# Loads ahead of the attention in another order: bias rows and first mask piece, first key columns, other masks, other values

## The chip, the cores and the metric

One of the eight cores of one Trainium2 chip runs the whole program. A core has five engines that run side by side and meet only at semaphores: TensorE (PE, matrix products; its weight loads are shown apart as PEld), VectorE (DVE), ScalarE (ACT), GpSimd (POOL) and SyncE (SP), which here does nothing but issue DMA transfers, one after the other, on one hardware queue. The metric is the device time of one launch in microseconds. Three runs of the kernel before took 882.78, 884.32 and 884.75 us, median 884.32 us.

## The reference

One encoder layer over 1024 tokens of 1024 channels, in float32:

```
xn = RMS(x);  q, k, v, u = split(xn @ w_in)          # 512 channels each
o_a = neighbourhood_attention(q, k, v, rpb)          # 8 heads of 64 channels
o_f = Re(DFT2 over positions and group channels)(u), then a linear map per group
h   = x + concat[RMS(o_a), RMS(o_f)] @ w_out
h   = h + MoE(RMS(h))                                # top-1 of 4 groups, top-2 of its 8 experts
out = RMS(h)
```

The tokens form a grid of 16 rows and 64 columns. In the attention each query sees a window of 8 rows by 16 columns, moved inward at the grid's edges, and a learned bias per head and relative position is added to the score before the softmax:

```
s = einsum('bchd,bicjhd->bhcij', q_row, k_win) * scale
s = s + rpb[:, dr, dc]
p = softmax(s over the window)
o = einsum('bhcij,bicjhd->bchd', p, v_win)
```

## The kernel before

The program is written out by hand, engine by engine; no scheduler reorders anything, and what sets the order is the order of the lines in each engine's block and the semaphores. It runs in stages: normalisation and transposition of x, the projection (lines 1281 to 1301), the Fourier branch (lines 1303 to 1349), the attention (lines 1352 to 1416), the output projection, the router, and the experts, which take about half of the span.

**The Fourier branch** follows the projection on TensorE. Its second half runs over four chunks of 128 channels: TensorE makes two products per chunk (`positions`, L1336 and L1338), ScalarE copies one of them (L641) and squares the finished chunk before (L635), and VectorE adds and subtracts them into yT (L869, L871, L872) and sums squares (L861).

**The attention** works on 8 query tiles of 8 rows by 16 columns (128 queries); `QT` lists them, first the four column positions b of the upper half (a = 0), then those of the lower half. Query tile q needs 12 rows by 32 columns of keys, 384 in all. A step m is one head of one tile, m = 8 q + head, 64 steps. For a step, POOL makes bm = mask - bias (L1166, a 128x384 tile; three buffers, so it is at most three steps ahead of VectorE), TensorE makes the scores (L1359), VectorE adds bm to them and takes the minimum (L879, `score`), ScalarE makes the exponentials (L683), TensorE transposes them (L1367), ScalarE or VectorE copies them out of PSUM in turn (L674, L886), and TensorE multiplies with the values (L1384). TensorE issues the scores of steps 0 and 1 after the last Fourier product, those of steps 2 and 3 a little later, so that the first scores lie in PSUM before anything else of the attention is there.

Between the first steps lies a rest of the Fourier branch: the last chunk's squares (ScalarE L635, VectorE L861), their sum over channels on TensorE (L1413, 16 small products after the values of step 2), a copy by VectorE (L912) and an inverse root on POOL (L1124, L1128) between the bm of steps 6 and 7.

**What the attention loads.** All of it goes through SP's queue, in the order of SP's lines. The values are first stored to a DRAM tensor (v_rows, L442, 16 stores, four semaphores v_stored) and loaded back gathered by window columns into vk: 16 slots of 512 channels, slot 4 g + b holding rows 4 g to 4 g + 3 of the 32 columns that start at COL_BASE[b] = 0, 8, 24 or 32. One load (L455) fills 32 partitions of two slots, those of b = 0 and 3 or those of b = 1 and 2; there are 32. The bias rows (bias_g, L459) are 8 loads of 16 partitions by 3768 numbers each, all read from one padded copy of rpb in DRAM, shifted by one number from partition to partition. The mask (L460) is one load of 128 x 3072 numbers, 384 for each of the 8 query tiles. vk, bias_g and the mask lie where the projection's operands were, and SP waits for the projection's end (proj_done) ahead of them. The bias and mask loads count on one semaphore, bias_in, and POOL waits for all nine of them before its first bm; TensorE waits for all 32 vk loads (vk_in) before the values of step 0. After them SP waits for f_rs, the inverse root above, before it loads w_out.

Of the kernel before, what the change touches and what calls it, by code (L numbers as in the profile page):

```python
# [18 lines left out]
GRID_W, ROWS = 64, 16  # L19
HEADS, DH = 8, 64  # L20
WIN_H, WIN_W = 8, 16
DM = 512
NC = DM // P
QR, QC = 8, 16
KR, KC = 12, 32
NK = KR * KC
COL_BASE = (0, 8, 24, 32)
# [72 lines left out]
def build(nc, io, out):  # L100
# [6 lines left out]
    v_dram = nc.dram_tensor("v_rows", (T, DM), f32).ap()  # L107
# [17 lines left out]
    def at(name, kb, shape, dtype=f32):  # L125

        return nc.alloc_sbuf_tensor_at(name, shape, dtype, offset=BASE + int(kb * 32) * 32)

    def sem(name):
        return ctx.enter_context(nc.semaphore(name))  # L130

    with ctx:
# [44 lines left out]
        vk = at("vk", 4, [P, 16, DM])  # L177
        bias_g = at("bias_g", 100, [P, G_LEN])
        mask = at("mask", 116, [P, 8, NK])
# [82 lines left out]
        w_loaded = [sem(f"w_loaded{i}") for i in range(2)]  # L262
# [6 lines left out]
            sem(n) for n in ("w_gained", "w_hi_set", "w_lo_set", "proj_done", "evac_act", "evac_dve"))  # L269
        v_stored = [sem(f"v_stored{i}") for i in range(4)]  # L270
        vk_in, rpb_mid, bias_in = (sem(n) for n in ("vk_in", "rpb_mid", "bias_in"))
        f1_done, f1_act, f1_dve, f2_done, f2_tmp, f2_dve, f_mid, f_mid_set, y_squared, y_summed, f_moved, f_rs = (
            sem(n) for n in ("f1_done", "f1_act", "f1_dve", "f2_done", "f2_tmp", "f2_dve", "f_mid", "f_mid_set", "y_squared", "y_summed", "f_moved", "f_rs"))
        bm_set, s_done, s_shift, p_set, p_tr, pT_act, pT_dve, pv_done = (
# [38 lines left out]
        for w, (kind, _) in enumerate(CHUNKS):  # L313
            if kind == "v":
                GROUPS += [(w, kind, None, t) for t in range(NT)]
            elif w == 0:
                GROUPS += [(w, kind, s, half) for half in (0, 1) for s in range(2)]
            else:
                GROUPS += [(w, kind, s, half) for s in range(2) for half in (1, 0)]
        CHUNK_END = [sum(x[0] <= w for x in GROUPS) for w in range(len(CHUNKS))]  # L320
        BY_ACT = [g for g, (_, kind, _, half) in enumerate(GROUPS) if kind in "qk" or (kind == "u" and half == 1)]
        BY_DVE = [g for g in range(len(GROUPS)) if g not in BY_ACT]

# [29 lines left out]
        def wait_pT(eng, m):  # L353

            eng.wait_ge(pT_dve if m % 2 else pT_act, m // 2 + 1)
# [55 lines left out]
        def _(sp):  # L411
            sp.dma_start(small[:], io["c_small"]).then_inc(consts_in, 16)
            sp.dma_start(slot_c[:], io["c_slots"]).then_inc(slotc_in, 16)
            for t in range(NT):
# [4 lines left out]
                if t == 0:  # L419
                    for k, name in ((0, "norm_mix"), (8, "g_attn_out"), (12, "g_four_out"), (16, "b_four")):  # L420
                        src = io[name].rearrange("o (k p) -> (o k) p", p=P)
# [16 lines left out]
            for w in (6, 7):  # L438
                for t in range(NT):
                    g = 24 + v_at  # L440
# [1 line left out]
                    sp.dma_start(v_dram[t * P:(t + 1) * P, 256 * (w - 6):256 * (w - 5)], v_out[:, v_at % 4, :])\  # L442
                      .then_inc(v_stored[v_at % 4], 16)
                    v_at += 1
            for i in range(4):
                sp.wait_ge(v_stored[i], 64)
            sp.wait_ge(proj_done, len(GROUPS))
            for g in range(4):
                for j in range(4):
                    for lo_b, hi_b in ((0, 3), (1, 2)):  # L450
                        row = (4 * g + j) * GRID_W + COL_BASE[lo_b]
                        gap = COL_BASE[hi_b] - COL_BASE[lo_b]
                        src = bass.AP(v_dram.tensor, row * DM, [[DM, KC], [gap * DM, 2], [1, DM]])
                        dst = vk[32 * j:32 * j + 32, 4 * g + lo_b:4 * g + hi_b + 1:hi_b - lo_b, :]
                        sp.dma_start(dst, src).then_inc(vk_in, 16)  # L455
            sp.wait_ge(rpb_mid, 48)
            for i in range(QR):
                src = bass.AP(rpb_dram, RPB_PAD + Z0 - RPB_C * i - (QC - 1), [[1, QC], [1, G_LEN]])
                sp.dma_start(bias_g[QC * i:QC * i + QC, :], src).then_inc(bias_in, 16)  # L459
            sp.dma_start(mask[:].rearrange("p a b -> p (a b)"), io["c_mask"]).then_inc(bias_in, 16)  # L460

            sp.wait_ge(f_rs, 1)
            def load_wo(i):
# [654 lines left out]
        def _(pool):  # L1118
            rms_count = [0]

            def rms(ss, ready, value, done, n):

                pool.wait_ge(ready, value)
                pool.tensor_scalar(ss, ss, 1.0 / n, EPS, ALU.mult, ALU.add).then_inc(rms_mid, 1)  # L1124
                rms_count[0] += 1
                pool.wait_ge(rms_mid, rms_count[0])
                e = half_neg[:, 0:1] if ss.shape[1] == 1 else half_neg[:, 0:1].broadcast_to(list(ss.shape))
                pool.tensor_tensor(ss, ss, e, ALU.pow).then_inc(done, 1)  # L1128
# [24 lines left out]
            def gain_wo(i):  # L1153
                n, c = i // KD, i % KD
                pool.wait_ge(wo_loaded[i % 3], 16 * (i // 3 + 1))
                pool.tensor_scalar(wo_raw[:, i % 3, :], wo_raw[:, i % 3, :], g_merged[:, c:c + 1], None, ALU.mult).then_inc(wo_gained, 1)

            pool.wait_ge(bias_in, 16 * (QR + 1))
            for m in range(M):
                q, hd = m // HEADS, m % HEADS  # L1160
                a, b = QT[q]
                if m >= 3:
                    pool.wait_ge(s_shift, m - 2)
                z = hd * RPB_R * RPB_C + (RPB_R // 2 - 4 * a) * RPB_C + (COL_BASE[b] - QC * b) + RPB_C // 2 - Z0
                view = bass.AP(bias_g, z, [[G_LEN, P], [RPB_C, KR], [1, KC]])
                pool.tensor_tensor(bm[:, m % 3, :].rearrange("p (r w) -> p r w", w=KC), mask[:, q, :].rearrange("p (r w) -> p r w", w=KC),  # L1166
                                   view, ALU.subtract).then_inc(bm_set, 1)
                if m == 6:
                    rms(ss_f[:], f_moved, 1, f_rs, DM)
                if q and hd == 6:  # L1170
                    rms(ss_o[:, q - 1:q], o_sq, q, o_rs, DM)
                if m >= 12 and m % 6 == 0 and (m - 12) // 6 < KD:
                    gain_wo((m - 12) // 6)
# [79 lines left out]
        def _(pe):  # L1253
# [48 lines left out]
            for i in range(8):  # L1302
# [3 lines left out]
                src = ((u_ee, u_even), (u_oe, u_odd))[odd][r // 2]  # L1306
# [63 lines left out]
            def values(m):  # L1370
                q, hd = m // HEADS, m % HEADS
                a, b = QT[q]
                if m == 0:
                    pe.wait_ge(vk_in, 16 * 32)
                if q == 1 and hd == 0:
                    pe.wait_ge(f_moved, 1)
                if q >= 2 and hd == 0:
                    pe.wait_ge(oT_set, q - 1)
                wait_pT(pe, m)


                part = slice(hd * DH, min((hd + 2) * DH, DM))
                for j in range(3):
                    last = pe.matmul(bank[5 + q % 2][:, part], pT[:, m % 2, j * P:(j + 1) * P],  # L1384
                                     vk[:, 4 * (a + j) + b, part], start=(j == 0), stop=(j == 2))
                last.then_inc(pv_done, 1)
# [80 lines left out]
            for t in range(NT + 1):  # L1467
                dst = bank[7][:, t * NF:(t + 1) * NF]
# [80 lines left out]
```

## Time and profile before

| | |
|---|---|
| three runs | 882.78, 884.32, 884.75 us; median 884.32 us |
| the profiled execution | 881.42 us, of which 879.5 us are its span |
| TensorE busy | 775.6 us, 88% of the span |
| VectorE, ScalarE, GpSimd busy | 471.3 us, 342.7 us, 311.6 us |
| the chain that ended last | PE 81%, DVE 6%, DMA 5% |

The span runs from the first to the last instruction; the 1.92 us between it and the execution's time lie around it. The chain is followed back from the last instruction, at each step to what released it; a piece that stands in it was waited for. Times in the rows are microseconds from the span's start.

### The profile page before, as it was taken

How to read it: one execution, taken by the hardware profiler on the slowest of the kernel's cores; microseconds unless marked ns; L12 is line 12 of the kernel's file. 1: busy time of each engine (PE TensorE's matmuls, PEld its weight loads, DVE VectorE, ACT ScalarE, POOL GpSimd, SP SyncE). 2: the span in 40 equal slices, each digit the busy share in tenths (PEclk: the TensorE clock that was granted, in tenths of full speed). 3: DMA queues.
4: the chain of work that ended last, by engine and by line, in shares of the span. 5: the costliest groups of instructions: out<-in, count | busy, mean ns of one | idle time of the engine just before them, and what ended most of it. 6: DMA issues, size and time to landing. Idle time of an engine off the chain costs nothing.

```text
span 879.5 us, 11013 instructions
## 1 busy us (share of the span) xinstructions
PE 775.6 (88%) x3945; PEld 601.2 (68%) x3945; DVE 471.3 (54%) x653; ACT 342.7 (39%) x539; POOL 311.6 (35%) x297
## 2 busy tenths in 40 slices
PE   4999999999979999999994499999999999999500
PEld 3787888999657777788884366667776677766300
DVE  5562111111246565644436657777677677777177
ACT  6411111101147677611212255545555545554032
POOL 4521110000047876221001324445444444443146
PEclk9999999999889999999996599999999999999955
DMA  9311110015920011026317459999999889993195
GB/s 330 125 49 48 48 48 1 31 42 140 171 90 25 25 37 52 33 103 223 149 72 320 174 198 355 370 361 361 372 364 373 345 351 360 363 374 146 43 386 210
DMA packets 46250, 168.71 MB, mean 192 GB/s; under 512 B 11350, under 2 KB 21755, under 8 KB 37628
## 3 DMA queue, kind: packets, MB, share of 16 engines
q1 hardware_dynamic: 36988, 151.31, 47.5%
q0 software_dynamic: 9216, 16.80, 5.2%
q8 instruction: 27, 0.44, 0.2%
q14 instruction: 19, 0.16, 0.1%
HBM read 157.32 MB, written 27.54 MB: 210 GB/s over the span
## 4 chain that ended last, share of the span: by engine, by line
PE 81%; DVE 6%; DMA 5%; issue 3%; SPq 2%; ACT 2%; POOL 1%; POOLq 0%; ACTq 0%; DVEq 0%
PE bank L359 17%; PE bank L361 17%; PE bank L360 17%; PE bank L1524 13%; PE bank L1384 5%; PE bank L1486 3%; PE bank L1367 3%; DMA mask<-c_mask 2%; PE bank L1359 2%; SPq L455 2%; PE bank L1453 1%; DVE fin L1106 1%; DMA y_pair<-y_rows 1%; PE bank L1509 1%; PE bank L1445 1%
## 5 line engine op out<-in xcount | busy, mean ns | idle before, releaser
L1061 DVE TENSOR_TENSOR gu_lo<-gu_raw,gu_hi 128x2048 fp32r<-128x2048 f32 x64 | 146.2, 2287 | 53.2 <-ACT gu_hi L731 53.2
L731 ACT ACTIVATE gu_hi<-gu_raw 128x2048 fp32r<-128x2048 f32 x64 | 122.3, 1914 | 0.0
L359 PE MATMUL bank<-gu_hi,xgT_hi 128*128 128x512 f32 x256 | 116.4, 455 | 4.0 <-DVE xgT_lo L1067 4.0
L1524 PE MATMUL bank<-dn_raw,hidT 128*128 128x512 f32 x256 | 115.2, 593 | 1.3 <-DVE y_sb L1075 1.3
L1166 POOL TENSOR_TENSOR bm<-mask,bias_g 128x384 f32<-128x384 f32 x64 | 57.7, 927 | 132.5 <-DMA mask<-c_mask 118.1
L361 PE MATMUL bank<-gu_hi,xgT_lo 128*128 128x512 f32 x256 | 102.3, 400 | 0.0
L360 PE MATMUL bank<-gu_lo,xgT_hi 128*128 128x512 f32 x256 | 102.1, 399 | 0.0
L1214 POOL TENSOR_TENSOR idx_y<-slot_all,zero_i 128x1 uint32<-128x1 uint32 x32 | 59.2, 1849 | 83.7 <-DVE y_sb L1075 83.7
L1524 PEld LDWEIGHTS bank<-dn_raw,hidT 128*128 128x128 f32 x256 | 46.2, 190 | 47.5 <-issue 47.4
L359 PE MATMUL bank<-xT_hi,w_hi 128*128 128x512 f32 x192 | 75.3, 392 | 1.5 <-DVE w_lo L795 1.5
L361 PE MATMUL bank<-xT_hi,w_lo 128*128 128x512 f32 x192 | 74.7, 389 | 0.0
L360 PE MATMUL bank<-xT_lo,w_hi 128*128 128x512 f32 x192 | 74.7, 389 | 0.0
L359 PEld LDWEIGHTS bank<-gu_hi,xgT_hi 128*128 128x128 f32 x256 | 49.1, 192 | 20.5 <-issue 7.2
L795 DVE TENSOR_TENSOR w_lo<-w_raw,w_hi 128x2048 fp32r<-128x2048 f32 x8 | 18.3, 2290 | 80.4 <-ACT w_hi L581 80.4
L360 PEld LDWEIGHTS bank<-gu_lo,xgT_hi 128*128 128x128 f32 x256 | 49.1, 192 | 16.0 <-issue 7.2
L361 PEld LDWEIGHTS bank<-gu_hi,xgT_lo 128*128 128x128 f32 x256 | 49.0, 192 | 10.9
L1384 PE MATMUL bank<-vk,pT 128*128 128x128 f32 (+1 forms) x384 | 54.6, 279 | 0.0
L879 DVE CUSTOM_DVE_ANT_0 s_sb<-bank,bm 128x384 f32<-128x384 f32 x64 | 35.3, 555 | 33.9 <-ACT p_sb L683 12.8
L765 ACT ACTIVATE hidT<-bank 128x256 f32<-128x256 f32 x32 | 12.3, 386 | 104.9 <-PE bank L1509 104.9
L1132 POOL TENSOR_TENSOR w_raw<-w_raw,cols 128x2048 f32<-128x2048 f32 x7 | 25.8, 3682 | 77.3 <-DMA w_raw<-w_in 77.3
L359 PE MATMUL bank<-wo_hi,mT_hi 128*128 128x512 f32 x128 | 50.6, 395 | 1.9 <-DVE mT_lo L922 1.9
L361 PE MATMUL bank<-wo_hi,mT_lo 128*128 128x512 f32 x128 | 50.0, 390 | 0.0
(203 smaller groups left out, 1515.9 us busy)
## 6 DMA issues: line engine op xcount, KB each, us to landing
gu_raw<-w_gu SPq DMA_DIRECT2D x32, 2048.0 KB, 14.7
dn_raw<-w_dn SPq DMA_DIRECT2D x32, 1024.0 KB, 9.1
w_raw<-w_in SPq DMA_DIRECT2D x8, 1024.0 KB, 5.2
y_pair<-y_rows SPq DMA_DIRECT2D x8, 1024.0 KB, 13.7
x_in<-x SPq DMA_DIRECT2D x8, 512.0 KB, 8.5
vk<-v_rows SPq DMA_DIRECT2D x32, 128.0 KB, 4.5
wo_raw<-w_out SPq DMA_DIRECT2D x16, 256.0 KB, 2.6
x_res<-x SPq DMA_DIRECT2D x16, 256.0 KB, 3.5
```

Source lines behind the costliest of these rows:

```text
L359: pe.matmul(dst, hi, rhi, start=first, stop=False)
L360: pe.matmul(dst, hi, rlo, start=False, stop=False)
L361: return pe.matmul(dst, lo, rhi, start=False, stop=last)
L731: act.activation(gu_hi[h_at][:, 4 * j:4 * j + 4, :], gu_raw[r][:, 4 * j:4 * j + 4, :], ACT.Copy).then_inc(gu_hi_set, 1)
L879: dve.tensor_tensor_reduce(out=s_sb[:, m % 2, :], in0=S_BANKS[m % 4][:, 0:NK], in1=bm[:, m % 3, :], scale=1.0, scalar=3e38, op0=ALU.add, o ...
L1061: dve.tensor_tensor(gu_lo[r][:, 4 * j:4 * j + 4, :], gu_raw[r][:, 4 * j:4 * j + 4, :], gu_hi[h_at][:, 4 * j:4 * j + 4, :].bitcast(f32), AL ...
L1166: pool.tensor_tensor(bm[:, m % 3, :].rearrange("p (r w) -> p r w", w=KC), mask[:, q, :].rearrange("p (r w) -> p r w", w=KC), view, ALU.sub ...
L1214: pool.tensor_tensor(idx_y[:, p2, :], slot_all[:, e2, 1:2], zero_i[:], ALU.add).then_inc(idxy_set, 1)
L1367: last = pe.transpose(bank[3 + m % 2][:, j * P:(j + 1) * P], p_sb[:, m % 2, j * P:(j + 1) * P], ident)
L1384: last = pe.matmul(bank[5 + q % 2][:, part], pT[:, m % 2, j * P:(j + 1) * P], vk[:, 4 * (a + j) + b, part], start=(j == 0), stop=(j == 2))
L1486: last = pe.transpose(bank[2 + d // 4][:, d % 4 * P:(d % 4 + 1) * P], xg[:, p1, d * P:(d + 1) * P], ident)
L1524: last = pe.matmul(bank[5 + half][:, :], hidT[:, c, :], dn_raw[rp][:, c, cols_], start=(c == 0), stop=(c == 1))
```

## The change

SP issues the loads ahead of the attention in another order, in smaller pieces of the mask, and its two groups of waits move with them. Two semaphores of the projection's weight loads, which have reached 64 by then, are used again under new names (mask_rest, vk_rest). SP issues 42 loads where it issued 41, since the mask is cut in two. POOL waits for the nine first loads as before (8 bias rows and now the first query tile's mask alone), and for the other masks at step 8. TensorE waits at step 0 for the 12 loads that hold b = 0 and 3 of rows 0 to 11, and at step 8 for the 20 others.

```diff
+        mask_rest, vk_rest = w_loaded
+        W_LOADS = 16 * 4
...
-            for i in range(4):
-                sp.wait_ge(v_stored[i], 64)
             sp.wait_ge(proj_done, len(GROUPS))
-            for g in range(4):
-                for j in range(4):
-                    for lo_b, hi_b in ((0, 3), (1, 2)):
-                        row = (4 * g + j) * GRID_W + COL_BASE[lo_b]
-                        gap = COL_BASE[hi_b] - COL_BASE[lo_b]
-                        src = bass.AP(v_dram.tensor, row * DM, [[DM, KC], [gap * DM, 2], [1, DM]])
-                        dst = vk[32 * j:32 * j + 32, 4 * g + lo_b:4 * g + hi_b + 1:hi_b - lo_b, :]
-                        sp.dma_start(dst, src).then_inc(vk_in, 16)
             sp.wait_ge(rpb_mid, 48)
             for i in range(QR):
                 src = bass.AP(rpb_dram, RPB_PAD + Z0 - RPB_C * i - (QC - 1), [[1, QC], [1, G_LEN]])
                 sp.dma_start(bias_g[QC * i:QC * i + QC, :], src).then_inc(bias_in, 16)
-            sp.dma_start(mask[:].rearrange("p a b -> p (a b)"), io["c_mask"]).then_inc(bias_in, 16)
+            mask_rows = io["c_mask"].rearrange("p (a b) -> p a b", b=NK)
+            sp.dma_start(mask[:, 0, :], mask_rows[:, 0, :]).then_inc(bias_in, 16)
+            for i in range(4):
+                sp.wait_ge(v_stored[i], 64)
+
+            def load_vk(g, lo_b, hi_b, which):
+                for j in range(4):
...
+                    sp.dma_start(dst, src).then_inc(which, 16)
+
+            for g in range(3):
+                load_vk(g, 0, 3, vk_in)
+            sp.dma_start(mask[:, 1:, :], mask_rows[:, 1:, :]).then_inc(mask_rest, 16)
+            for g in range(3):
+                load_vk(g, 1, 2, vk_rest)
+            load_vk(3, 0, 3, vk_rest)
+            load_vk(3, 1, 2, vk_rest)
...
+                if m == HEADS:
+                    pool.wait_ge(mask_rest, W_LOADS + 16)
...
-                    pe.wait_ge(vk_in, 16 * 32)
+                    pe.wait_ge(vk_in, 16 * 12)
+                if m == HEADS:
+                    pe.wait_ge(vk_rest, W_LOADS + 16 * 20)
```

On SP, between the stores of the values and the loads of w_out, stands before (the waits of an instruction are in brackets):

```order
L442 DMA v_rows<-v_out 128x256 [waits evac_dve] x16
L455 DMA vk<-v_rows 32x2x512 [waits v_stored3,v_stored2,proj_done,v_stored1,v_stored0]
L455 DMA vk<-v_rows 32x2x512 x31
L459 DMA bias_g<-rpb_padded 16x3768 [waits rpb_mid]
L459 DMA bias_g<-rpb_padded 16x3768 x7
L460 DMA mask<-c_mask 128x3072
L467 DMA wo_raw<-w_out 128x512 [waits f_rs]
```

and in the changed kernel, where the lines below the change have other numbers:

```order
L444 DMA v_rows<-v_out 128x256 [waits evac_dve] x16
L451 DMA bias_g<-rpb_padded 16x3768 [waits rpb_mid,proj_done]
L451 DMA bias_g<-rpb_padded 16x3768 x7
L453 DMA mask<-c_mask 128x384
L463 DMA vk<-v_rows 32x2x512 [waits v_stored2,v_stored3,v_stored1,v_stored0]
L463 DMA vk<-v_rows 32x2x512 x11
L467 DMA mask<-c_mask 128x2688
L463 DMA vk<-v_rows 32x2x512 x20
L478 DMA wo_raw<-w_out 128x512 [waits f_rs]
```

The bias rows have moved from behind the 32 vk loads to ahead of them, the wait for the stored values from ahead of everything to behind the first mask piece, and most of the mask to behind the first 12 vk loads.

On POOL, from the last weight chunk of the projection to the bm of step 13, stands before:

```order
L1132 TENSOR_TENSOR w_raw<-w_raw,cols 128x2048 [waits w_loaded1]
L1166 TENSOR_TENSOR bm<-mask,bias_g 128x384 [waits bias_in]
L1166 TENSOR_TENSOR bm<-mask,bias_g 128x384 x2
L1166 TENSOR_TENSOR bm<-mask,bias_g 128x384 [waits s_shift] x4
L1124 TENSOR_SCALAR ss_f<-ss_f 128x8 [waits f_moved]
L1128 TENSOR_TENSOR ss_f<-ss_f,half_neg 128x8 [waits rms_mid]
L1166 TENSOR_TENSOR bm<-mask,bias_g 128x384 [waits s_shift] x6
```

and in the changed kernel:

```order
L1143 TENSOR_TENSOR w_raw<-w_raw,cols 128x2048 [waits w_loaded1]
L1179 TENSOR_TENSOR bm<-mask,bias_g 128x384 [waits bias_in]
L1179 TENSOR_TENSOR bm<-mask,bias_g 128x384 x2
L1179 TENSOR_TENSOR bm<-mask,bias_g 128x384 [waits s_shift] x4
L1135 TENSOR_SCALAR ss_f<-ss_f 128x8 [waits f_moved]
L1139 TENSOR_TENSOR ss_f<-ss_f,half_neg 128x8 [waits rms_mid]
L1179 TENSOR_TENSOR bm<-mask,bias_g 128x384 [waits s_shift]
L1179 TENSOR_TENSOR bm<-mask,bias_g 128x384 [waits s_shift,w_loaded0]
L1179 TENSOR_TENSOR bm<-mask,bias_g 128x384 [waits s_shift] x4
```

Nothing moves on POOL; the bm of step 8 has got a second wait, for the other masks, under the semaphore's old name w_loaded0.

## Rows read from the trace of the kernel before

**Rows 1.** Chain of waits, 195 to 262 us: start, us, what.

```profile
205.48 0.44 DVE v_out L848
205.94 1.68 DMA v_rows<-v_out
207.77 0.33 SPq L455
...
223.74 0.42 SPq L459
...
227.44 20.14 DMA mask<-c_mask
247.65 0.94 POOL bm L1166
248.73 0.56 DVE s_sb L879
...
250.18 1.68 PE bank L1367 x6
```

**Rows 2.** Timeline of VectorE, then TensorE: start, us, instruction [idle before, releaser].

```profile
245.17 0.42 DVE L872 TENSOR_TENSOR yT<-y_tmp,bank 128x256 f32<-128x256 f32 x1
248.73 0.56 DVE L879 CUSTOM_DVE_ANT_0 s_sb<-bank,bm 128x384 f32<-128x384 f32 x1 [3.14 <-POOL bm L1166]
249.60 0.56 DVE L879 CUSTOM_DVE_ANT_0 s_sb<-bank,bm 128x384 f32<-128x384 f32 x1 [0.30 <-POOL bm L1166]
...
243.68 1.56 PE L1359 MATMUL bank<-kT,qT 64*128 64x384 f32 x8
250.18 1.68 PE L1367 MATMUL bank<-small,p_sb 128*128 128x128 f32 x6 [4.94 <-ACT p_sb L683]
```

**Rows 3.** DMA issues, 200 to 262 us: KB each, median us to landing.

```profile
vk<-v_rows SPq DMA_DIRECT2D x32, 128.0 KB, 4.5
bias_g<-rpb_padded SPq DMA_DIRECT2D x8, 235.5 KB, 12.4
mask<-c_mask SPq DMA_DIRECT2D x1, 1536.0 KB, 20.1
```

**Rows 4.** Stretches: length, busy per engine, granted clock, DMA share, GB/s.

```profile
208.50:227.00 18.50, 17.78 (x94) 14.55 (x93) 2.93 (x5) 2.72 (x5) 0.00 (x0) 0.74 1.03 223
227.50:241.50 14.00, 14.00 (x56) 9.28 (x55) 5.19 (x10) 3.33 (x5) 0.00 (x0) 1.00 1.03 140
241.50:246.00 4.50, 3.74 (x18) 2.08 (x16) 2.48 (x4) 1.57 (x2) 0.00 (x0) 1.00 0.82 309
```

**Rows 5.** Timeline of TensorE and POOL, first steps, with what needs the later loads.

```profile
251.73 1.62 PE L1384 MATMUL bank<-vk,pT 128*128 128x128 f32 x6
253.28 1.65 PE L1359 MATMUL bank<-kT,qT 64*128 64x384 f32 x4
...
267.13 0.83 PE L1384 MATMUL bank<-vk,pT 128*128 128x128 f32 x6
...
260.95 5.34 POOL L1166 TENSOR_TENSOR bm<-mask,bias_g 128x384 f32<-128x384 f32 x6
```

**Rows 6.** Timeline of ScalarE and VectorE in the first steps.

```profile
250.72 0.19 ACT L683 ACTIVATION_READ_ACCUMULATOR p_sb<-s_sb,s_min 128x1 f32 x1
251.09 0.49 ACT L674 ACTIVATE pT<-bank 128x384 f32<-128x384 f32 x1 [0.18 <-PE bank L1367]
...
252.56 1.49 DVE L861 TENSOR_TENSOR y_sq<-y_sq 128x1024 f32<-128x1024 f32 x1 [1.53 <-ACT y_sq L635]
```

**Rows 7.** Stretches as in rows 4: two at the lower clock.

```profile
214.50:215.00 0.50, 0.00 (x0) 0.00 (x0) 0.00 (x0) 0.50 (x1) 0.00 (x0) 1.00 1.13 217
...
217.40:227.50 10.10, 10.10 (x27) 7.41 (x26) 0.17 (x1) 0.69 (x1) 0.00 (x0) 0.50 1.14 232
248.10:254.90 6.80, 4.72 (x17) 2.90 (x17) 4.04 (x10) 3.78 (x9) 5.16 (x7) 0.50 0.01 2
255.00:261.00 6.00, 6.00 (x49) 5.25 (x50) 2.19 (x9) 2.81 (x9) 2.40 (x4) 1.00 0.00 0
```

More of the change, by code:

```diff
@@ L459, in _ @@
                 sp.dma_start(bias_g[QC * i:QC * i + QC, :], src).then_inc(bias_in, 16)
-            sp.dma_start(mask[:].rearrange("p a b -> p (a b)"), io["c_mask"]).then_inc(bias_in, 16)
+            mask_rows = io["c_mask"].rearrange("p (a b) -> p a b", b=NK)
[4 more added lines that the diff above has]
+                for j in range(4):
+                    row = (4 * g + j) * GRID_W + COL_BASE[lo_b]
+                    gap = COL_BASE[hi_b] - COL_BASE[lo_b]
+                    src = bass.AP(v_dram.tensor, row * DM, [[DM, KC], [gap * DM, 2], [1, DM]])
+                    dst = vk[32 * j:32 * j + 32, 4 * g + lo_b:4 * g + hi_b + 1:hi_b - lo_b, :]
+                    sp.dma_start(dst, src).then_inc(which, 16)
[6 more added lines that the diff above has]
+            load_vk(3, 1, 2, vk_rest)
             sp.wait_ge(f_rs, 1)
```

## The prediction

> **What bounds the kernel now.** I read the chain of waits first. It is TensorE's for 81% of the span; the one long piece that is not lies ahead of the attention [rows 1]: from the last store of the values (205.94) through the issuing of 32 vk loads (207.77 to 223.7) and 8 bias loads (to 227.4) to the landing of the mask, 20.14 us after its issue, and on to POOL's first bm at 247.65. The reader is to see that 41.7 us of chain hang on SP and its queue, while TensorE, VectorE and ScalarE do the Fourier branch beside it. What the wait costs is therefore not 20 or 40 us but what is left over once the Fourier work is done. That I read on the timeline of the engines that wait [rows 2]: VectorE ends its last Fourier instruction at 245.17 + 0.42 = 245.59 and idles 3.14 us until POOL's bm lets it start the first score at 248.73. TensorE ends its first four scores at 245.24 and idles 4.94 us until 250.18; by the chain this follows VectorE's start at 248.73 by 1.45 us of score and exponential. So 3.14 us is the wait itself.
>
> **The change part by part.**
>
> *Bias rows and first mask ahead of the values.* POOL's first bm needs 8 bias loads and now a mask of 384 numbers a row (196.6 kB) instead of 3072. SP can issue the bias once its last store is out (205.94 + about 0.3) and the projection is over, which it was before VectorE's last copy at 205.48 [rows 1]: about 206.3. Eight bias issues took 227.44 - 223.74 = 3.70 us, the mask's one more of these, 0.46: all out by 210.5. The bytes: 8 x 235.5 KB = 1.93 MB [rows 3]. In the stretch in which the bias moved, the queue ran at 140 GB/s; while the vk loads moved, at 223 [rows 4]. At 140 the bias is in 13.8 us after about 207.5, at 221.3, the mask piece under 1 us later. POOL's three bm of 0.94 us are then done by about 225.2, and VectorE wants the first at 245.59: 20 us to spare. For the bias to be late its rate would have to be under 52 GB/s (1.93 MB in 37 us).
>
> *The wait for the stored values moved behind them.* The stores had landed at 207.6 [rows 1]; SP comes to this wait at 210.5, so it costs nothing.
>
> *First key columns.* 12 loads of 128 KB, issued by about 216.5 (12 of 32 in 223.74 - 207.77 = 15.97 us), 1.57 MB at 223 GB/s: landed by about 229.5. The values of step 0 stand at 251.73 [rows 5], in the changed kernel 3 to 4 us earlier: 18 us to spare.
>
> *Other masks, and POOL's new wait at step 8.* 1.38 MB at the 309 GB/s of the stretch in which the mask moved [rows 4]: 4.5 us, landed by about 234. Of the six bm from 260.95 on [rows 5] the first is step 7's and step 8's begins near 261.9, some 3.5 us earlier after the change: 24 us to spare. Were it late, VectorE's scores and all behind them would wait.
>
> *Other values, and TensorE's new wait at step 8.* 20 loads, 2.62 MB at 223 GB/s, 11.8 us: landed near 246, where the queue fell silent before too, since the bytes are the same. Step 8's values stand at 267.13 [rows 5], after the change near 263.6: 17 us to spare. Behind this wait the whole of TensorE would be queued. The two extra semaphore waits and the one more load cost nothing that a row shows; SP next has to wait for f_rs anyway.
>
> *What is late next.* With bm there, VectorE starts score 0 at 245.59, right behind its Fourier work: **3.14 us earlier**. Nothing is gained past this, as VectorE, and the Fourier chain of TensorE and ScalarE ahead of it, are untouched.
>
> *What the start of the attention gives beside it.* Two things. POOL no longer makes its bm one by one ahead of VectorE (0.30 us of waiting before score 1 [rows 2]). And TensorE's idle time shrinks from 4.94 to about 1.8 us. Before, the granted clock fell to 0.50 at 248.1, in that idle time, and came back at 254.9, so TensorE worked from 250.18 to 254.9 at the 1.2 GHz level [rows 7]. At that level 0.91 us passed from the first transposes at 250.18 to ScalarE's copy of them at 251.09, and that copy waited 0.18 us for them behind the exponential that ended at 250.91 [rows 1, 6]. If the clock stays at 2.4 GHz, I estimate from the 0.91 us that 0.6 us are left of them, and the copy follows the exponential, which itself can come some 0.15 us earlier. That is 0.32 us on the path to the squares, VectorE's sum at 252.56 and score 3, and about 0.1 us more at the values of step 1. The products between (values 1.62, scores 1.65 us [rows 5]) take twice their later time but stand beside VectorE's 1.49 us sum and its wait of 1.53 us [rows 6], which end last. So a clock that stays up gives 0.4 us here, one that falls as before gives nothing; from above, were all of the 4.7 us of TensorE at the lower clock on the path, it would give 2.3 us. I take 0.4, as rows 6 show what ends last.
>
> The rows on the clock cut both ways: at 248.1 it fell in a gap of 4.94 us; at 217.4 it fell although TensorE had idled for under 1 us (the empty half microsecond from 214.5) and then worked on products of one column, and stayed down for 10.1 us [rows 7]. The Trainium skill ("TensorE: Matmul & The Clock Gate", section on HAM oscillation) says that long idle gaps of TensorE bring the slow clock back and that work without such gaps stays at the fast one. By that rule the shorter gap keeps the clock and the sum is 3.5 us; by the fall at 217.4, which needed no long gap, the lower clock can come all the same, and the sum is 3.1 us or, if it comes later than before, less. The first rival below is that case.
>
> *The sum.* 3.14 + 0.4 = **3.5 us**, against the profiled execution: 881.42 - 3.5 = 877.9 us (span 876.0). All later loads are released by semaphores of the work itself (w_out by f_rs, the experts by the output projection), so the whole rest moves up as one piece. That execution is 2.9 us under the median of the three runs; against the median, 884.32 - 3.5 = **880.8 us**.
>
> **The rivals.**
>
> *The lower clock comes later and lies on TensorE's own work.* Before, its 6.8 us covered the idle end and the steps that VectorE bounds; past step 3 TensorE bounds the attention (6.00 of 6.00 us busy from 255 [rows 7]). If a stretch of 6.8 us begins some 3 us later relative to the work, about 3 us of it fall on TensorE's path and cost half of that: the gain shrinks to about 1.6 us, **882.7 us**. For it: the fall at 217.4. Against it: the gap is 1.8 us, and steps 0 to 3 keep TensorE busy more than half of the time. Chance 0.14.
>
> *Slower: the lower clock as in the Fourier branch.* If it holds for 10.1 us as it did from 217.4, and all of it lies on the steps that TensorE bounds, it costs 5.05 us against 3.14 gained: **886.2 us**. It decides from 6.3 us of TensorE's path at the lower clock on. Against it: the columns of those products are long, unlike those ahead of 217.4. Chance 0.04.
>
> *Nothing gained: the first loads don't land first.* The mask piece of 4.5 us of bytes took 20.14 us because it was behind the others. If the queue shares its rate between all loads in flight instead of serving them in order, bias and first mask land when the queue falls silent, at 246 to 247.6 as now: **884.3 us**. Against it: vk loads landed 4.5 us after issue (median) while bias and mask, issued behind them, took 12.4 and 20.1 [rows 3], which is service in order. Chance 0.04.
>
> *More gained.* TensorE's products of the first steps were on the path after all, and the clock stays up: 3.14 + 2.3 = 5.4 us, **878.9 us**. Chance 0.08.
>
> **How the numbers follow.** My forecast, 880.8 us, has chance 0.70; with the scatter of the three runs (882.78 to 884.75) its own range is 879.3 to 882.2. The range with the rivals goes from 878.4 (the last rival, with half a microsecond of scatter) to 883.6 (the first rival with as much scatter on the other side); what is left out is the slower case, most of the one without gain, and the tails, under 2 in 10. A measurement of this kernel can tell 0.2%, 1.77 us, from no change. Faster by more than that: nearly all of the forecast (0.67), the last rival (0.08) and some of the first (0.08), 0.83. Slower: 0.04. Between: 0.13.
>
> **What would show it.** Right: POOL's first bm starts near 222 us, 25 us ahead of now; VectorE's first score starts with no idle time behind its last Fourier instruction, at about 245.6; TensorE's gap ahead of the first transposes is near 1.8 us; neither POOL nor TensorE shows a wait on a DMA at step 8. The clock's place after 245 decides between 3.1, 3.5 and less. Wrong: a first score still released by POOL's bm, a wait on vk or the mask at step 0 or 8, or a lower clock past the first four steps.

## The result and the profile after

The changed kernel took 877.82 us (median of 6 runs, 876.03 to 880.55), the kernel before in the same comparison 882.87 us (6 runs, 881.12 to 884.75). The ratio is 0.9943 with a 95% interval of 0.992 to 0.9966: it is faster by about 5 us, between 3.0 and 7.1 us. The profiled execution took 878.14 us (span 876.3 us), 3.28 us less than that of before. So the direction and the order of size came as forecast, and the interval of the gain still holds the 3.5 us of the sum, but the time lies 0.6 us under the range (878.4 to 883.6) and 3 us under the forecast of 880.8.

The page of after shows the wait gone from the chain: the mask, 20 us of [rows 1], is no longer among its lines, and POOL waits for the mask 95.7 us instead of 118.1, the time since its last work in the projection.

```profile
PE bank L361 17%; PE bank L362 17%; PE bank L363 17%; PE bank L1539 13%; PE bank L1399 4%; PE bank L1501 3%; PE bank L1380 3%; PE bank L1372 2%; PE bank L1349 2%; PE bank L1468 1%; DVE fin L1117 1%; DMA y_pair<-y_rows 1%; DMA x_in<-x 1%; PE bank L1322 1%; ACT p_sb L694 1%
...
L1179 POOL TENSOR_TENSOR bm<-mask,bias_g 128x384 f32<-128x384 f32 x64 | 57.8, 928 | 128.4 <-DMA mask<-c_mask 95.7
```

The timelines of POOL, VectorE and TensorE in the changed kernel answer to [rows 2]:

```profile
226.28 2.68 POOL L1179 TENSOR_TENSOR bm<-mask,bias_g 128x384 f32<-128x384 f32 x3 [95.69 <-DMA mask<-c_mask]
...
246.08 0.41 DVE L883 TENSOR_TENSOR yT<-y_tmp,bank 128x256 f32<-128x256 f32 x1
246.41 0.55 DVE L890 CUSTOM_DVE_ANT_0 s_sb<-bank,bm 128x384 f32<-128x384 f32 x1
246.89 0.55 DVE L890 CUSTOM_DVE_ANT_0 s_sb<-bank,bm 128x384 f32<-128x384 f32 x1
...
249.88 1.23 DVE L872 TENSOR_TENSOR y_sq<-y_sq 128x1024 f32<-128x1024 f32 x1 [1.43 <-ACT y_sq L646]
...
247.85 1.06 PE L1380 MATMUL bank<-small,p_sb 128*128 128x128 f32 x6 [1.70 <-ACT p_sb L694]
249.04 0.91 PE L1399 MATMUL bank<-vk,pT 128*128 128x128 f32 x6
...
253.87 1.84 PE L1428 MATMUL bank<-ones_col,y_sq 128*128 128x1 f32 x16
```

The first score starts with no idle time behind the last Fourier instruction; bm has been there for 19 us. TensorE's gap is 1.70 us instead of 4.94, and no wait on a DMA stands ahead of the first values. In this execution the first product of the Fourier branch starts 1.0 us later than in that of before (206.27, 205.28), so the 3.2 us between the spans are 3.14 us of wait, 0.73 us of the first steps (below) and 0.3 us of small differences, less 1.0 us from ahead of the change.

The loads themselves took longer than I had them, without harm. DMA issues of the same stretch as [rows 3], and two stretches with the columns of [rows 4]:

```profile
vk<-v_rows SPq DMA_DIRECT2D x32, 128.0 KB, 15.9
bias_g<-rpb_padded SPq DMA_DIRECT2D x8, 235.5 KB, 9.7
mask<-c_mask SPq DMA_DIRECT2D x1, 1344.0 KB, 21.6
...
mask<-c_mask SPq DMA_DIRECT2D x1, 192.0 KB, 15.2
...
217.80:227.90 10.10, 10.10 (x29) 7.76 (x29) 0.17 (x1) 0.69 (x1) 1.61 (x2) 0.50 0.94 143
247.85:254.65 6.80, 5.83 (x42) 4.50 (x42) 3.21 (x8) 4.17 (x11) 2.83 (x4) 1.00 0.01 5
```

The first mask piece landed 15.2 us after its issue at 211.0, near 226 (I had 222), the rest of the mask 21.6 us after 217.5, near 239 (I had 234). The Fourier branch has its 10.1 us at the 1.2 GHz level as before [rows 7]; the first steps of the attention run at 2.4 GHz here.

### The profile page after: what moved, and what is told of

The parts are those of the page before. It is cut to its first block, busy times and chain, and to the rows that moved or that the text cites. A ratio compares the mean times of both kernels' runs of the same rounds, so it can differ in the third digit from the quotient of the medians.

```text
span 876.3 us, 11016 instructions
## 1 busy us (share of the span) xinstructions
PE 773.5 (88%) x3945; PEld 599.8 (68%) x3945; DVE 470.9 (54%) x653; ACT 342.1 (39%) x539; POOL 311.4 (36%) x297
## 4 chain that ended last, share of the span: by engine, by line
PE 84%; DVE 6%; DMA 4%; issue 3%; ACT 2%; SPq 1%; POOL 0%; POOLq 0%; ACTq 0%; DVEq 0%
PE bank L361 17%; PE bank L362 17%; PE bank L363 17%; PE bank L1539 13%; PE bank L1399 4%; PE bank L1501 3%; PE bank L1380 3%; PE bank L1372 2%; PE bank L1349 2%; PE bank L1468 1%; DVE fin L1117 1%; DMA y_pair<-y_rows 1%; DMA x_in<-x 1%; PE bank L1322 1%; ACT p_sb L694 1%
## 5 line engine op out<-in xcount | busy, mean ns | idle before, releaser
L1179 POOL TENSOR_TENSOR bm<-mask,bias_g 128x384 f32<-128x384 f32 x64 | 57.8, 928 | 128.4 <-DMA mask<-c_mask 95.7
## 6 DMA issues: line engine op xcount, KB each, us to landing
vk<-v_rows SPq DMA_DIRECT2D x32, 128.0 KB, 15.9
```

## The experiments

The theory of the prediction (A) was a wait of 3.14 us and 0.4 us of the first steps; the expectations below, written after the result, give A about 0.8 us for the first steps, as the profile after had shown. Against it stood that the whole 5 us are real and come from somewhere else (B), that TensorE's clock is the main part (C), and that the cut of the loads and the two later waits matter as well (D).

**The changed kernel again.**

> The changed kernel as it is, timed again. Theory A (the change takes away the wait for bias and mask ahead of the first score, 3.14 us, and some 0.8 us in the first steps behind it): 3.5 to 4.2 us under the kernel before, ratio about 0.9955. Rival B (the 5.05 us between the medians are all real, and 1 us or more comes from somewhere else, as other traffic or another place of the lower clock): 5 us or more under it, ratio 0.9943 or lower.

Measured: 877.55 us against 883.17 (30 runs of before), ratio 0.9944 (0.9925 to 0.9963). So the gain is near 5 us again. This interval (3.3 to 6.6 us) too holds the prediction's 3.5 us at its edge: that the sum is too small is likely by both comparisons together, not shown by either alone. In its profile the Fourier branch was 1.5 us shorter than in the first profile of the changed kernel, as the lower clock in it lasted 6.6 us instead of 10.1 us:

```profile
220.00:226.60 6.60, 6.60 (x16) 4.56 (x17) 0.17 (x1) 0.69 (x1) 0.00 (x0) 0.50 0.93 117
```

That raised the question that [rows 2] can't answer: how long is the wait in another execution of the kernel before?

**The kernel before again, twice.**

> The kernel before, unchanged, one more profiled execution. Theory E (the wait ahead of the first score is the difference of two chains that each vary from execution to execution): the wait is another one than 3.14 us, anything from 3 to 6 us, longer where the lower clock in the Fourier branch lasted less than 10.1 us or the mask landed later than 42.3 us after the branch's start. Rival F (it is fixed): 3.0 to 3.3 us again.

> The kernel before once more, for the same question: theory E 3 to 6 us ahead of the first score, rival F 3.0 to 3.3 us.

Measured: 882.91 and 883.15 us, one run each. VectorE's and POOL's timelines of the first with its stretch at the lower clock, then the timelines of the second:

```profile
244.42 0.42 DVE L872 TENSOR_TENSOR yT<-y_tmp,bank 128x256 f32<-128x256 f32 x1
250.52 0.56 DVE L879 CUSTOM_DVE_ANT_0 s_sb<-bank,bm 128x384 f32<-128x384 f32 x1 [5.68 <-POOL bm L1166]
...
249.44 5.32 POOL L1166 TENSOR_TENSOR bm<-mask,bias_g 128x384 f32<-128x384 f32 x6 [118.97 <-DMA mask<-c_mask]
...
219.40:226.10 6.70, 6.70 (x15) 4.50 (x16) 0.17 (x1) 0.69 (x1) 0.00 (x0) 0.50 1.08 219
```

```profile
246.30 0.41 DVE L872 TENSOR_TENSOR yT<-y_tmp,bank 128x256 f32<-128x256 f32 x1
250.50 0.56 DVE L879 CUSTOM_DVE_ANT_0 s_sb<-bank,bm 128x384 f32<-128x384 f32 x1 [3.78 <-POOL bm L1166]
...
249.42 5.32 POOL L1166 TENSOR_TENSOR bm<-mask,bias_g 128x384 f32<-128x384 f32 x6 [118.78 <-DMA mask<-c_mask]
```

The same program waits 3.14, 3.78 or 5.68 us for the mask. The scores start at 250.5 in both of these executions, but in the first the branch is done 1.9 us earlier: its lower clock lasted 6.7 us, in the second 10.2 us. The loads vary as well: counted from the first product of the Fourier branch (205.28, 206.09 and 206.41 us), POOL's first bm starts after 42.4, 43.4 and 43.0 us, while the branch is done after 40.3, 38.8 and 40.3 us. The wait is the difference of two chains that do not vary together, and the execution that the prediction had read joins the earliest bm to a long branch.

**The Fourier branch made shorter, in both kernels.** The 12 one-column products of the branch's middle position, one block ahead of the first chunk, go in four pieces between the products of the first two chunks. VectorE's use of them moves behind the second chunk, and ScalarE's squares of the first chunk behind its copy of the third. TensorE's part of the edit:

```diff
-            for c in range(NC):
+            def middle(c):
                 col = slice(c * P, (c + 1) * P)
...
                 positions(bank[2 * (c % 2)], a_even, 0, col)
                 pe.wait_ge(f1_dve, 4)
+                if c < 2:
+                    middle(2 * c)
...
                 positions(bank[2 * (c % 2) + 1], b_odd, 1, col)
+                if c < 2:
+                    middle(2 * c + 1)
```

> The kernel before with the 12 one-column products of the Fourier branch (the middle position, L1326 and L1327) no longer in one block ahead of the first chunk but in four pieces between the products of the first two chunks; VectorE's and ScalarE's use of them moves with them. If the lower clock in the Fourier branch comes from that block, it goes, and the branch takes 35 to 37 us instead of 40.3. Theory E (the change is worth the difference of two chains, the loads' and the Fourier branch's, and the second varies with the clock): the mask still lands 42 to 44 us after the branch's start, the wait ahead of the first score grows from 3.14 to 6 to 8 us, and the time stays within 1 us of the kernel before. Rival F (the gain is a fixed 3.1 to 4 us): the time falls by what the branch is shorter, 3 us or more.

> The changed kernel with the same four pieces. Theory E: with the loads out of the way the shorter Fourier branch goes straight into the time: 3 to 5 us under the changed kernel, 7 to 10 us under the kernel before. Rival F: no further than the changed kernel plus what the kernel before gains by the same edit. If the lower clock stays where it is, both times are those of the kernels without the edit.

Measured: the kernel before with this edit 883.77 us, ratio 1.0005 (0.9987 to 1.0023); the changed kernel with it 873.96 us, ratio 0.9897 (0.9863 to 0.9931). VectorE's timeline and one or two stretches, the kernel before with the edit first, then the changed one with it:

```profile
240.62 0.42 DVE L871 TENSOR_TENSOR yT<-y_tmp,bank 128x256 f32<-128x256 f32 x1
250.00 0.56 DVE L881 CUSTOM_DVE_ANT_0 s_sb<-bank,bm 128x384 f32<-128x384 f32 x1 [8.97 <-POOL bm L1168]
...
218.00:228.00 10.00, 10.00 (x49) 7.53 (x47) 1.35 (x3) 1.37 (x2) 0.00 (x0) 1.00 1.16 234
241.00:251.40 10.40, 0.00 (x0) 0.00 (x0) 1.13 (x5) 0.71 (x2) 2.47 (x3) 0.73 0.50 156
```

```profile
240.55 0.41 DVE L882 TENSOR_TENSOR yT<-y_tmp,bank 128x256 f32<-128x256 f32 x1
240.88 0.55 DVE L892 CUSTOM_DVE_ANT_0 s_sb<-bank,bm 128x384 f32<-128x384 f32 x1
...
218.00:228.00 10.00, 10.00 (x49) 7.47 (x47) 1.35 (x3) 1.37 (x2) 2.54 (x3) 1.00 0.97 156
```

In both the clock stays at 1.00 through the branch, which ends 4.8 us earlier after its start than in the profile of before; half of the 10.1 us at the lower clock would be 5.05 us, so the clock is enough to explain it. In the kernel before, all of it goes into the wait (8.97 us, 1.0 us of it from a later first bm), and the time stays; in the changed kernel the first score follows the branch, and these four runs are shorter. Over the profiled executions the contrast is plain. In the kernel before, with this edit or without, a branch of 35.5, 38.8, 40.3 and 40.3 us went with 882.83, 882.91, 883.15 and 881.42 us. In the changed kernel, with this edit or without, 35.5, 38.7, 40.2 and 43.5 us (the last from the next run) went with 871.77, 876.79, 878.14 and 881.36 us. That is what the change did: it took the loads off the path, and left the Fourier branch there alone.

**That kernel once more**, since four runs are few.

> The changed kernel with the Fourier branch's one-column products in four pieces, timed again. Theory E: no lower clock in the branch, the first score right behind its last yT, which ends 35.5 us after the branch's start; 8.5 to 10 us under the kernel before, ratio 0.989 to 0.9905. Rival F (the four runs before were a good draw): 6 us or less under it.

Measured: 877.28 us, 8 runs from 872.05 to 881.65, ratio 0.9932 (0.9902 to 0.9962). The first score again starts right behind the branch, but the forecast of the clock fell. In the profiled execution, 881.36 us, the lower clock came later and lasted 17 us:

```profile
224.50:241.50 17.00, 17.00 (x43) 11.92 (x41) 2.19 (x5) 3.26 (x4) 2.68 (x3) 0.50 1.06 264
```

Rival F holds for these eight runs. The lower clock stood in the branch in all ten profiled executions without this edit and in one of four with it, so the edit seems to make it rarer, but it is not gone; whether it beats the changed kernel (877.55 and 877.82 us) for good stays open. All 12 runs of it have the median 875.8.

**The order alone.** Bias rows and the whole mask go ahead of the 32 loads of values, nothing is cut, and TensorE waits for all values at step 0 as before:

```diff
+            sp.wait_ge(proj_done, len(GROUPS))
+            sp.wait_ge(rpb_mid, 48)
+            for i in range(QR):
...
+            sp.dma_start(mask[:].rearrange("p a b -> p (a b)"), io["c_mask"]).then_inc(bias_in, 16)
             for i in range(4):
                 sp.wait_ge(v_stored[i], 64)
-            sp.wait_ge(proj_done, len(GROUPS))
             for g in range(4):
...
-            sp.wait_ge(rpb_mid, 48)
-            for i in range(QR):
...
-            sp.dma_start(mask[:].rearrange("p a b -> p (a b)"), io["c_mask"]).then_inc(bias_in, 16)
```

> The kernel before with the bias rows and the whole mask issued ahead of the 32 loads of values; nothing is cut, and the waits stay (all nine, all 32). Theory A: bias and mask land near 227 us, all values near 247, the values of step 0 are wanted at 249: the same as the changed kernel within 0.5 us, first score right behind the last Fourier instruction. Rival D (the cut and the two later waits are part of the gain): TensorE waits for the last values at step 0, and up to 2 us of the gain are gone.

Measured: 881.82 us, ratio 0.9984 (0.9968 to 1.0). Theory A missed; D holds, but some 3.5 us of the gain are gone where it had up to 2. TensorE's timeline and one stretch:

```profile
247.66 1.06 PE L1367 MATMUL bank<-small,p_sb 128*128 128x128 f32 x6 [1.70 <-ACT p_sb L683]
249.84 1.65 PE L1384 MATMUL bank<-vk,pT 128*128 128x128 f32 x6 [1.13 <-DMA vk<-v_rows]
...
248.80:255.40 6.60, 5.55 (x21) 4.25 (x22) 2.74 (x6) 3.23 (x8) 1.66 (x2) 0.50 0.01 4
```

The scores start right behind the branch, but the last values land at 249.8 where I had 247, and TensorE waits 1.13 us for them. The clock falls, and the first steps, up to the sums of squares on TensorE (L1413), take 10.05 us instead of 7.46 (246.22 to 256.27). Which part of this is the lower clock's and which the wait's, one profile doesn't tell; 1.13 us is the wait.

**The cut of the mask alone.** The order of values, bias and mask stays; the first query tile's piece goes ahead of the rest, and POOL waits for the rest at step 8:

```diff
-            sp.dma_start(mask[:].rearrange("p a b -> p (a b)"), io["c_mask"]).then_inc(bias_in, 16)
+            mask_rows = io["c_mask"].rearrange("p (a b) -> p a b", b=NK)
+            sp.dma_start(mask[:, 0, :], mask_rows[:, 0, :]).then_inc(bias_in, 16)
+            sp.dma_start(mask[:, 1:, :], mask_rows[:, 1:, :]).then_inc(w_loaded[0], 16)
```

> The kernel before with the mask cut in two, the first query tile's piece right behind the bias rows and the rest behind it, POOL's wait for the rest at step 8; the order of values, bias and mask stays. Theory A: bias lands by 242 to 244, the small piece within 1 us of it, the first bm is there at about 245 to 246, so VectorE starts the first score at 245.6 to 246.5: 2.5 to 4 us under the kernel before. Rival D (the bias rows must come first): first score near 248, under 1 us gained.

Measured: 880.29 us, ratio 0.9965 (0.9949 to 0.9982), some 3 us, as theory A had it, though the first score starts 1 us later than A had it, behind a branch that itself began later (207.22). POOL's and VectorE's timelines:

```profile
246.14 5.35 POOL L1170 TENSOR_TENSOR bm<-mask,bias_g 128x384 f32<-128x384 f32 x6 [114.61 <-DMA mask<-c_mask]
...
247.14 0.41 DVE L874 TENSOR_TENSOR yT<-y_tmp,bank 128x256 f32<-128x256 f32 x1
247.47 0.55 DVE L881 CUSTOM_DVE_ANT_0 s_sb<-bank,bm 128x384 f32<-128x384 f32 x1
```

The bm is there 0.4 us before it is wanted, 39.9 us after the branch's start; behind a branch of 38.8 us it would be 1.1 us late. The first steps take 8.07 us here where the changed kernel took 7.46. In the changed kernel the early bias rows leave room for both, but no run shows that they make up the other 2 us of its gain.

**The first mask piece last.** The changed kernel with this one load behind all values:

```diff
-            sp.dma_start(mask[:, 0, :], mask_rows[:, 0, :]).then_inc(bias_in, 16)
...
             load_vk(3, 1, 2, vk_rest)
+            sp.dma_start(mask[:, 0, :], mask_rows[:, 0, :]).then_inc(bias_in, 16)
```

> The changed kernel with one line moved: the first query tile's mask, 192 KB, is issued behind all the values instead of behind the bias rows. Theory A (only the landing of bias and first mask against the end of the Fourier branch counts): the piece lands when the queue falls silent, near 248 to 250, so VectorE idles 2 to 5 us ahead of the first score as in the kernel before, and the gain is gone, though all other loads are where the changed kernel has them. Rival B (the gain comes from the other order of the traffic as such): the first score stays late, but the time stays 2 us or more under the kernel before.

Measured: 883.16 us, one run, beside a median of 883.21 for before. VectorE's timeline:

```profile
244.60 0.41 DVE L883 TENSOR_TENSOR yT<-y_tmp,bank 128x256 f32<-128x256 f32 x1
250.21 0.56 DVE L890 CUSTOM_DVE_ANT_0 s_sb<-bank,bm 128x384 f32<-128x384 f32 x1 [5.20 <-POOL bm L1179]
```

192 KB in the wrong place bring the whole wait back, and with it the time: of the 2 us or more that theory B wanted from the order of the rest nothing shows. It is a single run, and single runs of the kernel before lie between 880.69 and 887.41 us here; what settles it is the wait.

**TensorE's gap filled.** The kernel before with eight products more, whose results nobody uses, between the scores of step 3 and the wait for the last yT:

```diff
                 if m == 0:
+                    for _ in range(8):
+                        pe.matmul(bank[6][:, 0:256], ident, small[:, 0:256], start=True, stop=True)
                     pe.wait_ge(f2_dve, NC)
```

> The kernel before with eight products of 128x256 more on TensorE in its idle time ahead of the first transposes; their results are used by nobody. They keep TensorE at work, so the granted clock should stay at 1.00 from 245 to 255, while the wait for the mask stays. Theory A: the clock alone is worth 0.3 to 0.5 us, so the time is that of the kernel before within 0.6 us. Rival C (the lower clock is the main part of what was gained): 2 us or more under it.

Measured: 882.07 us, ratio 0.9994 (0.9978 to 1.0009). Two stretches:

```profile
245.60:252.40 6.80, 4.24 (x21) 3.27 (x19) 1.83 (x7) 1.26 (x4) 3.10 (x4) 1.00 0.29 123
252.60:255.80 3.20, 3.19 (x13) 2.39 (x13) 1.97 (x4) 1.87 (x4) 2.03 (x3) 0.50 0.02 5
```

The products kept the clock up until 252.4, past the first transposes, and then it fell for 3.2 us all the same; the wait ahead of the first score was 4.36 us there. Theory C fell: with the clock up for most of the gap, the time is that of before. It doesn't give the price of the first steps at the lower clock, as it should have.

**POOL held.** The kernel before with one wait more:

```diff
+                if m == 4:
+                    pool.wait_ge(y_summed, NC - 1)
```

> The kernel before with one wait more: POOL starts the bm of step 4 only when VectorE's sum of the last chunk's squares is done. Theory G (that sum took 1.49 us instead of 1.23 us because POOL worked on bm beside it): the sum takes 1.23 us again, and from the first score to the sums on TensorE (L1413) pass 7.9 us, where it was 8.19 us in the kernel before and 7.46 us in the changed one; what is left over 7.46 us is the lower clock's part. Rival H (the lower clock stretched the first steps and the sum with them): the sum stays at 1.49 us and the distance at 8.2 us.

Measured: 884.49 us, one run, beside one of before at 883.28. VectorE's timeline and one stretch:

```profile
254.62 1.23 DVE L861 TENSOR_TENSOR y_sq<-y_sq 128x1024 f32<-128x1024 f32 x1 [1.53 <-ACT y_sq L635]
...
247.80:258.00 10.20, 5.76 (x21) 3.95 (x22) 4.44 (x12) 4.30 (x11) 5.65 (x7) 0.50 0.02 8
```

With POOL out of the way VectorE's sum takes 1.23 us again instead of 1.49 [rows 6]. The distance to the sums on TensorE missed, though: 8.70 us, where I had 7.9, with the lower clock lasting 10.2 us here against 6.8 us in [rows 7]. So the sum's part is shown. The clock's part shows without POOL's in the second profile of the changed kernel with the four pieces: there too the sum took 1.23 us, the clock was low for 3.4 us of the first steps, and they took 7.94 us instead of 7.46. Its first score, its sum and the sums on TensorE:

```profile
249.06 0.55 DVE L892 CUSTOM_DVE_ANT_0 s_sb<-bank,bm 128x384 f32<-128x384 f32 x1
...
252.53 1.23 DVE L871 TENSOR_TENSOR y_sq<-y_sq 128x1024 f32<-128x1024 f32 x1 [1.43 <-ACT y_sq L646]
...
257.00 1.84 PE L1435 MATMUL bank<-ones_col,y_sq 128*128 128x1 f32 x16
```

That is 0.48 us for this stretch; with POOL held it was 1.24 us for a longer one, so it varies.

**The third chunk's sum moved**, on top of the four pieces:

```diff
-                if c >= 2:
-                    sum_squares(c - 1)
+                if c == 2:
+                    sum_squares(1)
...
                 if m == 2:
+                    sum_squares(NC - 2)
                     sum_squares(NC - 1)
```

> The same, and VectorE's sum of the third chunk's squares (1.23 us, ahead of the last chunk's yT) moved behind score 2, where VectorE idles 1.43 us. Theory: the last yT and the first score start 0.5 us earlier and the sums fit into the idle time: 0.3 to 0.6 us under the kernel without this move. Rival: the two sums in a row end later than one did, and the products that sum the squares on TensorE wait: no gain or 0.5 us lost.

Measured: 875.83 us (4 runs), ratio 0.9897 (0.986 to 0.9934), the same as without it. VectorE's timeline, then POOL's:

```profile
244.26 3.44 DVE L871 TENSOR_TENSOR y_sq<-y_sq 128x1024 f32<-128x1024 f32 x2
...
242.95 3.67 POOL L1182 TENSOR_TENSOR bm<-mask,bias_g 128x384 f32<-128x384 f32 x3 [12.74 <-DVE s_min L892]
```

The rival was right that the two sums end later, by a way that it hadn't named. The branch is 0.4 us shorter, but the sums now stand beside POOL's bm and take 3.44 us instead of 2 x 1.23, the three bm 3.67 us instead of 2.69; score 3 starts 0.7 us later after score 0.

## Why the prediction was right and wrong

**Right: what the chain was and what takes its place.** The first score starts right behind the last Fourier instruction, POOL's first bm 20 us ahead of its use, no wait on a DMA at step 0, and the landing of the first mask decides when the first score starts (the first mask last: all of the wait back). TensorE's gap was forecast as 1.8 us and measured 1.70 us. The rest of the program moved up as one piece: from the sums of squares on TensorE to the end are 622.58 us before (256.92 to 879.5) and 622.43 after.

**Wrong: the term of 3.14 us, "the wait itself".** It was read from one execution and taken as a property of the kernel. Three executions of the kernel before waited 3.14, 3.78 and 5.68 us, mean 4.2; the one I had read was the shortest, and two more with the same order of loads (TensorE's gap filled, POOL held) waited 4.36 and 4.77. One of the rows for it was there: the lower clock of 10.1 us in the Fourier branch [rows 7] lies on the chain that covers the wait, so with a shorter one the wait is longer. I had weighed that stretch only for what the clock might cost at the attention's start. That the mask lands up to 1 us later after the branch's start could be seen only in further executions.

**Wrong by half: the first steps, 0.4 us.** From the first score to the sums of squares on TensorE are 8.19 us before (248.73 to 256.92) and 7.46 after (246.41 to 253.87): 0.73 us; the later profiles of the two kernels have 8.23, 8.10 and 7.46. The line of before is

```profile
256.92 1.84 PE L1413 MATMUL bank<-ones_col,y_sq 128*128 128x1 f32 x16
```

ScalarE's first copy came 0.36 us earlier against the first score, where I had 0.32, and about 0.1 us net came behind VectorE's copy for step 1, as forecast; the missing 0.26 us are VectorE's sum, 1.49 us beside POOL's bm and 1.23 us without. I had used its duration and not asked why the same instruction took 1.23 us in the branch. The Trainium skill ("SBUF — State Buffer", section "Who interferes with whom") says that a VectorE instruction with two inputs in SBUF contends with a GpSimd instruction that reads SBUF; the trace agrees, 1.49 against 1.23 us, and POOL held gives 1.23.

Together: the mean wait 4.2 us and 0.7 us of first steps are 4.9 us; the two comparisons gave 5.05 us between the medians, and by the ratio of 0.9944 4.9 us under 883.17 (5.6 us between the medians). With intervals of 2 us to either side the agreement within 0.2 us is partly luck. So is that the 877.9 us, which the sum gave against the profiled execution, came within 0.3 us of the 878.14 of the changed kernel's: that pair held the shortest wait, and 1.0 us of its gain was lost ahead of the change.

**Wrong: the base.** I put the sum on the median of three runs, 884.32 us. With 6 runs the kernel before is at 882.87, with 30 at 883.17. The three runs were the upper half of the draw: the other three of the six took 881.12 to 882.96. That is 1.2 to 1.5 us of the 3.0 us between 880.8 and 877.82; the sizes above are the other 1.5 us. The range went down by 2.4 us only, for a gain up to 5.4 us and half a microsecond of scatter, and had nothing for the median of three itself, whose runs lay 2 us apart. Its upper ends do not follow from the words that give them, either: 0.43 us over the median of the three makes 881.2, not 882.2, and half a microsecond over the first rival 883.2, not 883.6.

**The rivals.** None took place in the two profiles of the changed kernel. The one with more gained came near in size (5.4 us, where 5 were measured), but not by its mechanism: the first steps gave 0.73 us and not 2.3. Two of the other mechanisms did show in the experiments. Behind a gap of 1.7 us the lower clock came in the cut of the mask alone and in the second profile of the changed kernel with the four pieces, 3.4 us long; it stayed up in three others with that gap, both profiles of the changed kernel among them. (With the order alone it fell behind gaps of 1.70 and 1.13 us.) So a short gap doesn't keep the clock up for sure, while in the six executions with a gap of 4.9 us or more ahead of the first transposes it fell each time. And the slower rival's long stretch, 17 us, came in the Fourier branch, not in the attention.

**Left out: what the cut of the values is worth.** I gave the first key columns 18 us to spare and the cut no price. In the changed kernel TensorE waits for none of them; but the order alone, with the wait for all values at step 0, lost most of the gain. The cut of the values is a part of the change that pays, and the prediction didn't say what it would cost to leave it out.

## What to carry to other kernels

A wait is the difference of two chains. Before its length goes into a sum, ask of both whether they vary between executions, above all whether a stretch at the lower clock lies on the one that covers the other, and read it in more than one. When the late load is moved up, look for the next wait at the same place: here it was 192 KB of mask, then the last of the values. And a gain that is worked out within one execution should be set against a base of many runs, or given as a ratio.

## What the runs showed of the hardware that was not expected

- The granted clock of TensorE in the Fourier branch fell to 0.50 while TensorE was busy without a gap of over 1 us, for 6.6 to 10.2 us in the five profiles of the two kernels, each time in or right behind the block of one-column products; with these in four pieces it stayed at 1.00 in three profiled executions and fell for 17 us in a fourth. What in the block matters no run separates. How long it stays down differs between executions of one program.
- The bias and the first mask of the changed kernel took from 208 to 226 at 135 GB/s mean, while the stretch behind it moved 255:

```profile
208.00:226.00 18.00, 17.28 (x101) 14.58 (x101) 2.93 (x5) 3.00 (x6) 0.00 (x0) 0.77 1.02 135
226.00:246.00 20.00, 20.00 (x78) 13.23 (x77) 7.17 (x13) 5.55 (x7) 2.68 (x3) 0.95 1.06 255
```

  The 16-partition rows of 15 KB, each read shifted by one number from the same small tensor, were slow in both places, behind the values at 140 GB/s [rows 4] and ahead of them at 135. Whether it is the shift, the 16 partitions or the shared source, no run tells.
- SP's issuing was slower with more loads ahead in the queue: the last 20 vk issues of the changed kernel took 19.06 us, 0.95 us each, with 15.9 us to landing, where the 32 of [rows 1] took 0.5 us each with 4.5 us to landing. Nobody waited for SP there.
